# RWKV-7 loop on TensorE, ScalarE and VectorE: the steps in another order, with the inverse one turn and the state two turns behind the projections

## The chip, the cores and the metric

One Trainium2 chip, all eight NeuronCores. Each core computes one prompt sequence of 2048 own tokens and 16 of the 128 decode rows; the cores exchange nothing. The metric is the device time in microseconds of the slowest core. "TensorE" is PE, "VectorE" DVE, "ScalarE" ACT in the rows.

## What is computed

Two trunk layers, a Conformer convolution layer and an RWKV-7 layer, each followed by an MLP with a squared ReLU. The change is in the RWKV-7 layer. Its core is this recurrence over the tokens (the state S is 64 x 64 for each of 16 heads):

```
def _wkv7_step(S, inp):
    r_t, w_t, k_t, v_t, kk_t, a_t = inp
    sa = jnp.einsum('bhvk,bhk->bhv', S, -kk_t)
    S = (S * w_t[:, :, None, :] + sa[..., None] * (kk_t * a_t)[:, :, None, :]
         + v_t[..., None] * k_t[:, :, None, :])
    y = jnp.einsum('bhvk,bhk->bhv', S, r_t)
    return S, y
```

r, k and v are products of the shifted, mixed, normalised input with 1024 x 1024 weights; the decay w, the rate a and the gate g come from low-rank products; kk is k scaled and normalised per head; the output is normalised per head, a bonus term is added, and it is gated and multiplied by w_o.

## The kernel before

A core handles its 2112 columns in three groups of 704. For each group it runs load, convolution layer, MLP 0, the RWKV layer, MLP 1 and the final norm. In the RWKV layer a front part makes the mixed inputs, and then a loop goes over 11 chunks of 64 tokens (T = 64, NCH = 11). After the loop comes the product with w_o (L876).

In a chunk the recurrence is solved in closed form. The steps come in three families.

- The a stage: the projections `a_k`, `a_v`, `a_r` (64 matmuls of 128x128 by 64 columns each, L597), the small low-rank products `a_w2`, `a_a2`, `a_g2` (L591), the sums of squares `a_ks`, the f32 broadcast `a_ki` (L672), the bonus `a_bon` (L680), and the flip of v `a_vt`. ScalarE turns w2 into the log decay (ea, eb, ew), VectorE runs the prefix sum `a_cs` over it (L1624), ScalarE takes the exponentials (e1, pc, e2), and VectorE builds the scaled operands rt, kt, at, bt and the rest.
- The b stage: the flip of kt and bt (`b_flip`, step T), five blocks of products between the operands (N, NT, Arb, Aak, Ark, each 16 matmuls of 64x64, L548), masked by VectorE, and then the inverse of a unit triangular 64 x 64 matrix by five levels. Level lv squares M and its transpose MT on TensorE, ScalarE copies both back (L1049), TensorE multiplies MT into R, and VectorE adds the product to R (R1 to R4, and RF from R5). Level lv needs the copies of level lv - 1.
- The c stage: W and U (TensorE, copied back by ScalarE as Wb and Ub), the new state S (Sa, Sm on VectorE, Sbf on ScalarE), the output Y, its head norm (ctr, an f32 matmul of 512 columns, L810; sq; var; gl; gr) and z0 to z3 on VectorE, which write the gated output.

Each engine has its own program with the steps in an order written out by hand in its `rwkv(g)` (TensorE L821, ScalarE L1265, VectorE L1828), and an engine executes its list strictly in order. `run(step, g, i)` emits a step only where 0 <= i < 11. All steps of one engine and family add to one semaphore; a `Seq` (L300 to L325) gives the order of its steps, so that a step can wait for a count. Before, the a and b stages and W of chunk i stand in one turn of the loop, and R5, U, S, Y and the rest of the c stage of chunk i - 1 in that turn too.

The PSUM banks are shared in a fixed order: bank 1 for k, v, g2, ki; bank 2 for w2, a2, ks, vt, bon; bank 0 for r; bank 3 for T, Aak and M; bank 4 for N, Arb and MT; bank 5 for NT, Ark and R; bank 6 for W, Y, var; bank 7 for U, S, ctr. Each use waits for the reader of the use before (`bank_free`). kb, tok and the IB buffers are double, gT, PCc and bonb triple.

Of the kernel before, what the change touches and what calls it, by code (L numbers as in the profile page):

```python
# [16 lines left out]
NCH = 11  # L17
# [70 lines left out]
def build():  # L88
# [29 lines left out]
    def seq(name, names):  # L118
        return Seq(st.enter_context(nc.semaphore(name)), names)
# [84 lines left out]
    T = 64  # L204
# [22 lines left out]
    Wb = b16(8, T)  # L227
# [161 lines left out]
    def tensor_program(pe):  # L389
# [306 lines left out]

# [3 lines left out]
        def b_N(g, i):  # L700
            c = g * NCH + i
            w.wait_ge(*ACT2.at(c - 1, "MT5"))
            w.wait_ge(*DVE1.at(c, "at"))
            w.wait_ge(*DVE1.at(c, "bt"))
            if c == 0:
                w.wait_ge(*DVEF.at(0, "bt"))
            blocks(4, [(kbt(c)[1], xk[:, :, cols(i)])]).then_inc(*PE2.step(c, "N"))

        def b_NT(g, i):
            c = g * NCH + i  # L710
            w.wait_ge(*DVE2.at(c - 1, "RF"))
            w.wait_ge(*DVE1.at(c, "at"))
            w.wait_ge(*DVE1.at(c, "bt"))
            if c == 0:
                w.wait_ge(*DVEF.at(0, "bt"))
            blocks(5, [(xk[:, :, cols(i)], kbt(c)[1])]).then_inc(*PE2.step(c, "NT"))

        def b_Aak(g, i):
            c = g * NCH + i
            w.wait_ge(*ACT2.at(c, "tok"))  # L720
            w.wait_ge(*DVE1.at(c, "kt"))
            w.wait_ge(*DVE1.at(c, "at"))
            if c == 0:
                w.wait_ge(*DVEF.at(0, "bt"))
            blocks(3, [(kbt(c)[0], xk[:, :, cols(i)])]).then_inc(*PE2.step(c, "Aak"))

        def b_Arb(g, i):
            c = g * NCH + i
            w.wait_ge(*DVE2.at(c, "N"))
            w.wait_ge(*DVE1.at(c, "bt"))  # L730
            w.wait_ge(*DVE1.at(c, "rt"))
            if c == 0:
                w.wait_ge(*DVEF.at(0, "bt"))
            blocks(4, [(kbt(c)[1], xr[:, :, cols(i)])]).then_inc(*PE2.step(c, "Arb"))

        def b_Ark(g, i):
            c = g * NCH + i
            w.wait_ge(*DVE2.at(c, "NT"))
            w.wait_ge(*DVE1.at(c, "kt"))
            w.wait_ge(*DVE1.at(c, "rt"))  # L740
            if c == 0:
                w.wait_ge(*DVEF.at(0, "bt"))
            blocks(5, [(kbt(c)[0], xr[:, :, cols(i)])]).then_inc(*PE2.step(c, "Ark"))

        def b_M(g, i, lv):
# [74 lines left out]

        def rwkv(g):  # L821
            front(g)
            for i in range(NCH + 1):
                run(a_w2, g, i)
                run(b_R, g, i - 1, 5)
                run(a_a2, g, i)
                run(a_k, g, i)
                run(c_U, g, i - 1)
                run(a_v, g, i)
                run(a_ks, g, i)  # L830
                run(c_S, g, i - 1)
                run(a_g2, g, i)
                run(a_r, g, i)
                run(a_ki, g, i)
                run(a_vt, g, i)
                run(c_Y, g, i - 1)
                run(c_ctr, g, i - 1)
                run(b_NT, g, i)
                run(b_N, g, i)
                run(b_flip, g, i)  # L840
                run(c_var, g, i - 1)
                run(b_Arb, g, i)
                run(a_bon, g, i)
                run(b_Aak, g, i)
                run(b_Ark, g, i)
                run(b_MT, g, i, 1)
                run(b_M, g, i, 1)
                run(c_W, g, i)
                run(b_MT, g, i, 2)
                run(b_R, g, i, 1)  # L850
                run(b_M, g, i, 2)
                run(b_MT, g, i, 3)
                run(b_M, g, i, 3)
                run(b_R, g, i, 2)
                run(b_MT, g, i, 4)
                run(b_R, g, i, 3)
                run(b_M, g, i, 4)
                run(b_MT, g, i, 5)
                run(b_R, g, i, 4)
            if g == 0:  # L860
                sample()
            w.wait_ge(WSEM["Wo"], 16 * (g + 1))
# [71 lines left out]
    def scalar_program(act):  # L934
# [330 lines left out]
        def rwkv(g):  # L1265
            front(g)
            if g == 0:
                w.wait_ge(O_SHS, 16)
            for i in range(NCH + 1):
# [5 lines left out]
                run(a_k32, g, i)  # L1275
                run(a_ksq, g, i)
                run(a_e1, g, i)
                run(a_a32, g, i)
                run(a_pc, g, i)
                run(a_e2, g, i)  # L1280
                run(c_Ub, g, i - 1)
                run(a_vT, g, i)
                run(a_gT, g, i)
                run(a_kl, g, i)
                run(a_ki, g, i)
                run(a_vtok, g, i)
                run(c_yT, g, i - 1)
                run(c_Sbf, g, i - 1)
                run(c_sq, g, i - 1)
                run(b_tok, g, i)  # L1290
                run(c_gl, g, i - 1)
                run(c_gr, g, i - 1)
                run(b_MT, g, i, 1)
                run(b_M, g, i, 1)
                run(c_Wb, g, i)
                run(b_MT, g, i, 2)
                run(b_M, g, i, 2)
                run(b_MT, g, i, 3)
                run(b_M, g, i, 3)
                run(b_M, g, i, 4)  # L1300
                run(b_MT, g, i, 4)
                run(b_MT, g, i, 5)

        def sample():
            for h in range(2):
# [38 lines left out]
    def vector_program(dve):  # L1344
# [483 lines left out]
        def rwkv(g):  # L1828
            front(g)
            if g == 0:  # L1830
                w.wait_ge(O_SHS, 16)
            for i in range(NCH + 1):
                run(b_R, g, i - 1, 4)
                run(b_R, g, i - 1, 5)
                run(a_cs, g, i)
                run(a_u1, g, i)
                run(a_u2, g, i)
                run(a_k2, g, i)
                run(a_kmax, g, i)
                run(a_kt, g, i)  # L1840
                run(c_Sa, g, i - 1)
                run(c_Sm, g, i - 1)
                run(a_rt, g, i)
                run(a_kk, g, i)
                run(a_b, g, i)
                run(a_at, g, i)
                run(a_bt, g, i)
                run(a_rk, g, i)
                run(b_N, g, i)
                run(b_NT, g, i)  # L1850
                run(b_Arb, g, i)
                run(b_Aak, g, i)
                run(b_Ark, g, i)
                run(b_R0, g, i)
                run(a_bonv, g, i)
                run(b_R, g, i, 1)
                run(c_z0, g, i - 1)
                run(c_z1, g, i - 1)
                run(b_R, g, i, 2)
                run(a_bon, g, i)  # L1860
                run(b_R, g, i, 3)
                run(c_z2, g, i - 1)
                run(c_z3, g, i - 1)
# [344 lines left out]
```

## Time and profile before

| | us |
|---|---|
| median of 3 runs | 3216.08 |
| lowest, highest | 3141.51, 3270.47 |
| the profiled run | 3153.69 |
| span of its slowest core | 3152.1 |
| spans of its eight cores | 3090.8 to 3152.1 |

| engine, slowest core | busy us | share of the span |
|---|---|---|
| TensorE matmul | 2482.1 | 79% |
| TensorE weight load | 1768.9 | 56% |
| VectorE | 1542.8 | 49% |
| ScalarE | 1087.6 | 35% |
| GpSimd | 130.7 | 4% |

The shares are means over stages of very different kind. The MLPs and the convolution are dense matmul work; the RWKV loop is many short steps on three engines. What a change of the loop is worth is read from the loop's own windows.

### The profile page before, as it was taken

The page shows a single profiled execution, that of the slowest core. Times are in us where ns is not written, and L with a number is a line of the kernel's source. Part 1 is how long each engine was busy: PE and PEld are TensorE (multiplying, and loading weights), DVE is VectorE, ACT ScalarE, POOL GpSimd, SP SyncE. Part 2 cuts the span into 40 slices and gives each one's busy share as a digit, 9 for nine tenths or more (in the row PEclk, how much of TensorE's full clock was granted, in tenths as well). Part 3 has the DMA queues.
Part 4 walks back from the last instruction along what each step waited for, and adds up shares of the span by engine and source line. Part 5 has one row for each costly group of instructions (what it writes and reads, how often), then busy time and mean ns, then how long its engine had stood idle before and what let it go on. Part 6 is the DMA issues. An engine that isn't in the chain of part 4 may idle for free.

```text
span 3152.1 us, 80529 instructions; the slowest of 8 cores (3090.8 to 3152.1 us)
## 1 busy us (share of the span) xinstructions
PE 2482.1 (79%) x34259; PEld 1768.9 (56%) x34292; DVE 1542.8 (49%) x2794; ACT 1087.6 (35%) x1879; POOL 130.7 (4%) x170
## 2 busy tenths in 40 slices
PE   4877795777779958799577777986879958777798
PEld 2544463676746645466376764654546537666465
DVE  3344206666644643475766664323354176666332
ACT  2133204555533021430455552212143135555221
POOL 0001000000010000000000000000000000000000
PEclk9988787778769979999778777997989968877799
DMA  9218608000078255260700016625425170002641
GB/s 115 30 28 112 103 1 122 3 3 3 3 126 121 61 135 89 34 107 30 121 3 3 3 33 109 103 37 119 67 43 80 8 114 4 3 3 50 104 68 37
DMA packets 147640, 184.40 MB, mean 59 GB/s; under 512 B 19446, under 2 KB 100598, under 8 KB 147255
## 3 DMA queue, kind: packets, MB, share of 16 engines
q0 software_dynamic: 129216, 147.86, 31.1%
q1 hardware_dynamic: 18071, 31.39, 4.2%
q8 instruction: 276, 4.52, 0.6%
q14 instruction: 77, 0.63, 0.1%
HBM read 313.45 MB, written 15.73 MB: 104 GB/s over the span
## 4 chain that ended last, share of the span: by engine, by line
PE 65%; DVE 9%; DMA 9%; issue 8%; ACT 8%; SPq 1%; DVEq 0%; ACTq 0%; POOL 0%; POOLq 0%
PE ps L528 15%; PE ps L517 12%; PE ps L548 9%; PE ps L597 7%; PE ps L449 7%; DMA ring<-w_in 4%; ACT A L1049 4%; PE ps L435 3%; PE ps L810 2%; PE ps L876 2%; DVE A L1563 2%; PE ps L672 2%; DVE A L1364 2%; PE ps L501 1%; DVE A L1606 1%
## 5 line engine op out<-in xcount | busy, mean ns | idle before, releaser
L548 PE MATMUL ps<-A 64*64 64x64 bf16 x12144 | 353.2, 208 | 183.1 <-ACT A L1049 104.6
L528 PE MATMUL ps<-A 128*128 128x352 bf16 (+1 forms) x3072 | 477.1, 320 | 0.0
L548 PEld LDWEIGHTS ps<-A 64*64 64x64 bf16 x12144 | 312.3, 123 | 252.3 <-issue 246.3
L517 PE MATMUL ps<-A,ring 128*128 128x352 bf16 (+1 forms) x2304 | 378.1, 329 | 51.4 <-DMA ring<-w_in 32.8
L528 PEld LDWEIGHTS ps<-A 128*128 128x128 bf16 x3072 | 306.2, 100 | 169.7
L1463 DVE TENSOR_TENSOR A<-ps,A 128x352 bf16<-128x352 f32 (+1 forms) x384 | 201.9, 526 | 294.2 <-ACT A L1039 291.8
L517 PEld LDWEIGHTS ps<-A,ring 128*128 128x128 bf16 x2304 | 233.9, 102 | 194.4 <-issue 58.8
L1049 ACT ACTIVATE A<-ps 128x512 bf16<-128x512 f32 (+1 forms) x429 | 245.8, 596 | 228.6 <-PE ps L548 144.3
L1039 ACT ACTIVATE A<-ps 128x352 f32<-128x352 f32 (+1 forms) x384 | 178.7, 465 | 373.7 <-DVE A L1463 239.2
L597 PE MATMUL ps<-A 128*128 128x64 bf16 x6336 | 251.2, 209 | 32.7 <-ACT A L1141 32.4
L597 PEld LDWEIGHTS ps<-A 128*128 128x128 bf16 x6336 | 241.5, 109 | 36.0 <-issue 35.7
L949 ACT ACTIVATE A<-hT 128x1408 bf16<-128x1408 f32 (+1 forms) x60 | 79.1, 1371 | 466.6 <-DVE hT L1469 389.4
L449 PE MATMUL ps<-A 128*128 128x352 bf16 x1488 | 227.7, 313 | 0.2 <-ACT A L969 0.2
L1563 DVE TENSOR_TENSOR A<-ps,A 128x512 bf16<-128x512 f32 x231 | 159.2, 689 | 126.7 <-PE ps L548 119.5
L1469 DVE TENSOR_TENSOR hT<-ps,hT 128x352 f32<-128x352 f32 x96 | 50.5, 526 | 335.8 <-PE ps L528 335.7
L1373 DVE TENSOR_TENSOR A<-identb,cT 128x3968 bf16<-128x3968 bf16 x24 | 103.0, 4290 | 222.2 <-PE ps L449 222.2
L449 PEld LDWEIGHTS ps<-A 128*128 128x128 bf16 x1488 | 145.1, 98 | 80.1 <-issue 0.4
L435 PE MATMUL ps<-A,ring 128*128 128x352 bf16 x768 | 137.9, 339 | 61.1 <-DVE A L1405 33.2
L1563 DVE TENSOR_TENSOR A<-A 128x512 f32<-128x512 f32 (+2 forms) x256 | 170.0, 668 | 13.4 <-DVE A L1563 1.4
L435 PEld LDWEIGHTS ps<-A,ring 128*128 128x128 bf16 x768 | 78.5, 105 | 117.0 <-issue 70.6
L517 PE MATMUL ps<-A 128*128 128x352 bf16 (+1 forms) x768 | 118.5, 316 | 10.6 <-DMA A<-w_in 10.6
L1364 DVE SCALAR_TENSOR_TENSOR A<-hT,cT,A 128x352 bf16<-128x352 f32 (+3 forms) x192 | 96.5, 580 | 46.5 <-ACT A L957 46.5
(219 smaller groups left out, 2827.2 us busy)
## 6 DMA issues: line engine op xcount, KB each, us to landing
A<-w_out POOLq DMA_DIRECT2D x48, 1024.0 KB, 20.4
ring<-w_in POOLq DMA_DIRECT2D x36, 1024.0 KB, 10.1
ring<-w_pw POOLq DMA_DIRECT2D x24, 512.0 KB, 7.5
A<-w_in POOLq DMA_DIRECT2D x12, 1024.0 KB, 11.6
A<-xp SPq DMA_DIRECT2D x15, 512.0 KB, 4.3
y_p<-A SPq DMA_DIRECT2D x15, 512.0 KB, 2.8
ring<-w_pw POOLq DMA_DIRECT2D x6, 1024.0 KB, 9.2
A<-w_r POOLq DMA_DIRECT2D x3, 2048.0 KB, 24.1
```

The lines of the kernel that those rows point to most:

```text
L435: ins = pe.matmul(ps[ba + half][:, 0:TW], lhsT=W[:, k, half * 256 + (j % 2) * 128:half * 256 + (j % 2) * 128 + 128], rhs=hnb[:, k, tile(t) ...
L449: ins = pe.matmul(ps[6 + t][:, 0:TW], lhsT=dg[j % 2][:, tap, :], rhs=gluj[j % 2][:, t * TW + tap:t * TW + tap + TW], start=(tap == 0), sto ...
L517: ins = pe.matmul(ps[n % 8][:, 0:width(g, l, t)], lhsT=W[:, k, (f % 4) * 128:(f % 4) * 128 + 128], rhs=mhn[:, k, tw(g, l, t)], start=(k == ...
L528: ins = pe.matmul(ps[n % 8][:, 0:width(g, l, t)], lhsT=wo[:, f, o * 128:(o + 1) * 128], rhs=hid[:, f, tw(g, l, t)], start=(f == 0), stop=( ...
L548: ins = pe.matmul(ps[b][q, j * 64:(j + 1) * 64], lhsT=L[q, j, :], rhs=Rr[q, j, :], start=(pi == 0), stop=(pi == len(pairs) - 1))
L597: ins = pe.matmul(ps[b][:, o * 64:(o + 1) * 64], lhsT=Wt[:, k, o * 128:(o + 1) * 128], rhs=x[:, k, cols(i)], start=(k == 0), stop=(k == 7))
L1039: act.activation(out=rl[n % 2][:, 0:width(g, l, t)], in_=ps[n % 8][:, 0:width(g, l, t)], func=AF.Relu).then_inc(*ACTM.step(r * 64 + n, "n"))
L1049: return act.activation(out=out, in_=v3(ps[b][:], k), func=AF.Copy)
L1364: ins = dve.scalar_tensor_tensor(out=dst[:, k, cl], in0=hT[:, k, cl], scalar=cv(grow, k), in1=nrsb[t][:, 0:nw(n, t)], op0=ALU.mult, op1=AL ...
L1373: dve.tensor_tensor(out=dg[j % 2], in0=identb[:].unsqueeze(1).to_broadcast([128, 31, 128]), in1=cT[:, j, R_WDW:R_WDW + 31].unsqueeze(2).to ...
L1463: dve.tensor_tensor(out=hid[:, f, tw(g, l, t)], in0=ps[n % 8][:, 0:width(g, l, t)], in1=rl[n % 2][:, 0:width(g, l, t)], op=ALU.mult).then_ ...
L1563: return dve.tensor_tensor(out=out, in0=in0, in1=in1, op=op)
```

## The change

The order of the steps changes in all three lists, and the loop runs 13 turns in place of 12. In turn i the a stage still works on chunk i. The b stage (flips, N to Ark, levels 1 to 4, R1 to R4) and W now work on chunk i - 1; MT5, R5, U, S, Y, ctr and var work on chunk i - 2. On VectorE, N, NT and Arb keep the index i but stand at the end of the turn, and R5 (RF) at its end with index i - 1. The a stage's steps change places among themselves too. The `Seq` lists are rewritten to the new order, and in the first chunk, where padding columns are cleared, the waits name the memset that is now the last (`at`, before `bt`). No step is added, removed or changed in size. No buffer is added. The diff, with the removed lines of the loops left out (the kernel's functions above show them); the second hunk of the waits stands for six alike:

```diff
--- before.py
+++ after.py
@@ -297,9 +297,9 @@
-    PE1 = seq("pe_a", ["w2", "a2", "k", "v", "ks", "g2", "r", "ki", "vt", "bon"])
-    ACT1 = seq("act_a", ["ea", "eb", "ew", "aa", "ab", "k32", "ksq", "e1", "a32", "pc", "e2", "vT", "gT", "kl", "ki", "vtok"])
-    DVE1 = seq("dve_a", ["cs", "u1", "u2", "k2", "kmax", "kt", "rt", "kk", "b", "at", "bt", "rk", "bonv", "bon"])
+    PE1 = seq("pe_a", ["w2", "k", "a2", "v", "ks", "r", "g2", "vt", "ki", "bon"])
+    ACT1 = seq("act_a", ["ea", "eb", "ksq", "k32", "ew", "aa", "ab", "a32", "vT", "e1", "pc", "e2", "kl", "ki", "gT", "vtok"])
+    DVE1 = seq("dve_a", ["cs", "u1", "u2", "kmax", "k2", "rt", "rk", "kt", "kk", "bonv", "b", "bt", "at", "bon"])
@@ -311,15 +311,15 @@
-    PE2 = seq("pe_b", ["NT", "N", "T", "Arb", "Aak", "Ark", "MT1", "M1", "MT2", "R1", "M2", "MT3", "M3", "R2", "MT4", "R3", "M4", "MT5", "R4", "R5"])
-    ACT2 = seq("act_b", ["tok", "MT1", "M1", "MT2", "M2", "MT3", "M3", "M4", "MT4", "MT5"])
-    DVE2 = seq("dve_b", ["N", "NT", "Arb", "Aak", "Ark", "R0", "R1", "R2", "R3", "R4", "RF"])
+    PE2 = seq("pe_b", ["N", "T", "NT", "Arb", "Aak", "Ark", "MT1", "M1", "R1", "MT2", "M2", "R2", "MT3", "M3", "R3", "MT4", "M4", "R4", "MT5", "R5"])
+    ACT2 = seq("act_b", ["tok", "MT1", "M1", "MT2", "M2", "MT3", "M3", "MT4", "M4", "MT5"])
+    DVE2 = seq("dve_b", ["N", "NT", "Arb", "Aak", "R0", "Ark", "R1", "R2", "R3", "R4", "RF"])
-    ACT3 = seq("act_c", ["Wb", "Ub", "yT", "Sbf", "sq", "gl", "gr"])
+    ACT3 = seq("act_c", ["Wb", "Ub", "yT", "sq", "Sbf", "gl", "gr"])
-    DVEF = seq("dve_first", ["hn", "xx", "kt", "rt", "at", "bt", "f0", "f1", "f2", "f3", "f4", "f5"])
+    DVEF = seq("dve_first", ["hn", "xx", "rt", "kt", "bt", "f0", "f1", "f2", "f3", "f4", "f5", "at"])
@@ -688,7 +688,7 @@
...
             if c == 0:
-                w.wait_ge(*DVEF.at(0, "bt"))
+                w.wait_ge(*DVEF.at(0, "at"))
             if i == 0:
...
@@ -820,43 +820,43 @@
...
+            for i in range(NCH + 2):
+                run(b_MT, g, i - 2, 5)
                 run(a_w2, g, i)
+                run(a_k, g, i)
+                run(b_R, g, i - 2, 5)
+                run(b_N, g, i - 1)
                 run(a_a2, g, i)
+                run(b_flip, g, i - 1)
+                run(c_U, g, i - 2)
+                run(b_NT, g, i - 1)
+                run(b_Arb, g, i - 1)
                 run(a_v, g, i)
+                run(b_Aak, g, i - 1)
                 run(a_ks, g, i)
+                run(b_Ark, g, i - 1)
+                run(c_S, g, i - 2)
+                run(b_MT, g, i - 1, 1)
+                run(c_Y, g, i - 2)
+                run(b_M, g, i - 1, 1)
+                run(a_r, g, i)
+                run(b_R, g, i - 1, 1)
+                run(b_MT, g, i - 1, 2)
+                run(b_M, g, i - 1, 2)
                 run(a_g2, g, i)
+                run(a_vt, g, i)
+                run(c_ctr, g, i - 2)
+                run(b_R, g, i - 1, 2)
+                run(b_MT, g, i - 1, 3)
+                run(b_M, g, i - 1, 3)
                 run(a_ki, g, i)
+                run(c_var, g, i - 2)
+                run(b_R, g, i - 1, 3)
                 run(a_bon, g, i)
+                run(b_MT, g, i - 1, 4)
+                run(b_M, g, i - 1, 4)
+                run(c_W, g, i - 1)
+                run(b_R, g, i - 1, 4)
...
@@ -1266,40 +1266,40 @@
...
+            for i in range(NCH + 2):
                 run(a_ea, g, i)
                 run(a_eb, g, i)
+                run(a_ksq, g, i)
+                run(a_k32, g, i)
                 run(a_ew, g, i)
                 run(a_aa, g, i)
+                run(b_tok, g, i - 1)
                 run(a_ab, g, i)
+                run(c_Ub, g, i - 2)
+                run(a_a32, g, i)
+                run(a_vT, g, i)
                 run(a_e1, g, i)
                 run(a_pc, g, i)
+                run(b_MT, g, i - 1, 1)
+                run(b_M, g, i - 1, 1)
                 run(a_e2, g, i)
+                run(c_yT, g, i - 2)
                 run(a_kl, g, i)
                 run(a_ki, g, i)
+                run(b_MT, g, i - 1, 2)
+                run(b_M, g, i - 1, 2)
+                run(a_gT, g, i)
                 run(a_vtok, g, i)
+                run(c_sq, g, i - 2)
+                run(b_MT, g, i - 1, 3)
+                run(b_M, g, i - 1, 3)
+                run(c_Sbf, g, i - 2)
+                run(c_gl, g, i - 2)
+                run(b_MT, g, i - 1, 4)
+                run(b_M, g, i - 1, 4)
+                run(c_gr, g, i - 2)
+                run(b_MT, g, i - 1, 5)
+                run(c_Wb, g, i - 1)
...
@@ -1829,38 +1829,38 @@
...
+            for i in range(NCH + 2):
+                run(a_cs, g, i)
+                run(b_Aak, g, i - 1)
+                run(b_R0, g, i - 1)
+                run(a_u1, g, i)
+                run(b_Ark, g, i - 1)
+                run(a_u2, g, i)
+                run(a_kmax, g, i)
+                run(a_k2, g, i)
+                run(c_Sa, g, i - 2)
+                run(b_R, g, i - 1, 1)
+                run(a_rt, g, i)
+                run(a_rk, g, i)
+                run(c_Sm, g, i - 2)
+                run(b_R, g, i - 1, 2)
+                run(a_kt, g, i)
+                run(a_kk, g, i)
+                run(b_R, g, i - 1, 3)
+                run(a_bonv, g, i)
+                run(a_b, g, i)
                 run(b_R, g, i - 1, 4)
+                run(a_bt, g, i)
+                run(a_at, g, i)
+                run(a_bon, g, i)
+                run(c_z0, g, i - 2)
                 run(b_R, g, i - 1, 5)
                 run(b_N, g, i)
+                run(c_z1, g, i - 2)
                 run(b_NT, g, i)
+                run(c_z2, g, i - 2)
                 run(b_Arb, g, i)
+                run(c_z3, g, i - 2)
...
```

## Rows read from the trace of the kernel before

**Rows 1.** The page: its first line, and the group of small matmuls.

```profile
span 3152.1 us, 80529 instructions; the slowest of 8 cores (3090.8 to 3152.1 us)
...
L548 PE MATMUL ps<-A 64*64 64x64 bf16 x12144 | 353.2, 208 | 183.1 <-ACT A L1049 104.6
```

**Rows 2.** Windows: all three loops summed; one period, with clock, DMA share, GB/s last.

```profile
sum 1100.00, PE 822.55 PEld 726.05 DVE 675.52 ACT 599.73 POOL 13.40; mean PE 274.18 PEld 242.02 DVE 225.17 ACT 199.91 POOL 4.47
...
1802.14:1833.22 31.08, 24.43 (x731) 21.41 (x730) 20.34 (x38) 17.90 (x34) 0.00 (x0) 0.83 0.01 4
```

**Rows 3.** Timeline of VectorE: start, us, line, operation, [idle before]. L1624 is the prefix sum.

```profile
1554.13 1.56 DVE L1624 TENSOR_TENSOR_SCAN A<-onesf,A 128x64 f32<-128x64 f32 x8 [4.42 <-ACT A L1105]
...
1565.80 0.68 DVE L1563 TENSOR_TENSOR A<-A 128x512 bf16<-128x512 f32 x1
...
1844.50 0.69 DVE L1563 TENSOR_TENSOR A<-A,ps 128x512 f32<-128x512 f32 x1 [1.21 <-PE ps L672]
1845.29 0.69 DVE L1563 TENSOR_TENSOR A<-A 128x512 f32<-128x512 f32 x1
1845.90 0.68 DVE L1685 SCALAR_TENSOR_TENSOR A<-A 128x512 bf16<-128x512 f32 x1
...
1867.23 1.56 DVE L1624 TENSOR_TENSOR_SCAN A<-onesf,A 128x64 f32<-128x64 f32 x8 [0.32 <-ACT A L1105]
```

**Rows 4.** Timeline of TensorE within one period, pieces with x16 and more mostly.

```profile
1823.88 0.94 PE L548 MATMUL ps<-A 64*64 64x64 bf16 x48 [0.33 <-ACT A L1049]
1825.72 1.15 PE L548 MATMUL ps<-A 64*64 64x64 bf16 x48 [0.89 <-ACT A L1049]
...
1832.53 3.36 PE L597 MATMUL ps<-A 128*128 128x64 bf16 x64
...
1837.22 2.03 PE L597 MATMUL ps<-A 128*128 128x64 bf16 x64 [0.96 <-ACT A L1141]
1839.17 0.40 PE L658 MATMUL ps<-A,Ekk 128*16 128x64 bf16 x8
...
1842.40 1.99 PE L672 MATMUL ps<-A,Bkk 16*128 16x64 f32 x16
...
1846.55 2.05 PE L810 MATMUL ps<-ring,ctr 128*128 128x512 f32 x2 [1.02 <-ACT ring L1049]
1848.53 1.06 PE L548 MATMUL ps<-A 64*64 64x64 bf16 x32
```

**Rows 5.** Windows in that period; PEclk, DMA share and GB/s stand last.

```profile
1831.50:1835.50 4.00, 3.90 (x81) 3.83 (x82) 2.26 (x9) 2.56 (x5) 0.00 (x0) 0.57 0.01 4
1835.50:1845.50 10.00, 9.04 (x284) 8.52 (x281) 5.66 (x10) 5.44 (x12) 0.00 (x0) 1.00 0.02 3
1845.50:1852.50 7.00, 5.50 (x110) 3.83 (x111) 4.27 (x7) 3.58 (x6) 0.00 (x0) 0.52 0.01 2
```

**Rows 6.** Timeline of ScalarE, the copy and the square of k.

```profile
1835.99 0.60 ACT L1049 ACTIVATE A<-ps 128x512 f32<-128x512 f32 x1 [1.66 <-PE ps L597]
1836.48 0.59 ACT L1141 ACTIVATE A<-ps 128x512 bf16<-128x512 f32 x1
```

**Rows 7.** Timeline of TensorE at the second loop's edges: w2(0), w2(10), NT(10), w_o.

```profile
1550.82 0.39 PE L591 MATMUL ps<-A 66*128 66x64 bf16 x8 [0.70 <-ACT A L1081]
...
1864.33 0.61 PE L591 MATMUL ps<-A 66*128 66x64 bf16 x8
...
1882.51 1.06 PE L548 MATMUL ps<-A 64*64 64x64 bf16 x32
...
1916.78 13.38 PE L876 MATMUL ps<-A 128*128 128x352 bf16 x75 [6.37 <-DVE A L1563]
```

**Rows 8.** Windows of the first MLP's output part, and of the MLP after the loop.

```profile
380.00:480.00 100.00, 100.00 (x556) 60.26 (x555) 11.17 (x22) 5.43 (x8) 0.00 (x0) 0.81 0.00 1
980.00:1100.00 120.00, 120.00 (x806) 78.72 (x805) 71.52 (x121) 20.31 (x40) 5.24 (x6) 1.00 0.38 70
```

More of the change, by code:

```diff
@@ L705, in b_N @@
             if c == 0:
-                w.wait_ge(*DVEF.at(0, "bt"))
+                w.wait_ge(*DVEF.at(0, "at"))
             blocks(4, [(kbt(c)[1], xk[:, :, cols(i)])]).then_inc(*PE2.step(c, "N"))
@@ L714, in b_NT @@
             if c == 0:
-                w.wait_ge(*DVEF.at(0, "bt"))
+                w.wait_ge(*DVEF.at(0, "at"))
             blocks(5, [(xk[:, :, cols(i)], kbt(c)[1])]).then_inc(*PE2.step(c, "NT"))
@@ L723, in b_Aak @@
             if c == 0:
-                w.wait_ge(*DVEF.at(0, "bt"))
+                w.wait_ge(*DVEF.at(0, "at"))
             blocks(3, [(kbt(c)[0], xk[:, :, cols(i)])]).then_inc(*PE2.step(c, "Aak"))
@@ L732, in b_Arb @@
             if c == 0:
-                w.wait_ge(*DVEF.at(0, "bt"))
+                w.wait_ge(*DVEF.at(0, "at"))
             blocks(4, [(kbt(c)[1], xr[:, :, cols(i)])]).then_inc(*PE2.step(c, "Arb"))
@@ L741, in b_Ark @@
             if c == 0:
-                w.wait_ge(*DVEF.at(0, "bt"))
+                w.wait_ge(*DVEF.at(0, "at"))
             blocks(5, [(kbt(c)[0], xr[:, :, cols(i)])]).then_inc(*PE2.step(c, "Ark"))
@@ L822, in rwkv @@
             front(g)
-            for i in range(NCH + 1):
+            for i in range(NCH + 2):
+                run(b_MT, g, i - 2, 5)
                 run(a_w2, g, i)
-                run(b_R, g, i - 1, 5)
+                run(a_k, g, i)
+                run(b_R, g, i - 2, 5)
+                run(b_N, g, i - 1)
                 run(a_a2, g, i)
-                run(a_k, g, i)
-                run(c_U, g, i - 1)
+                run(b_flip, g, i - 1)
+                run(c_U, g, i - 2)
+                run(b_NT, g, i - 1)
+                run(b_Arb, g, i - 1)
@@ L829, in rwkv @@
                 run(a_v, g, i)
+                run(b_Aak, g, i - 1)
                 run(a_ks, g, i)
-                run(c_S, g, i - 1)
-                run(a_g2, g, i)
-                run(a_r, g, i)
-                run(a_ki, g, i)
[L835 to L842, printed above, removed]
@@ L843, in rwkv @@
-                run(a_bon, g, i)
[L844 to L857, printed above, removed]
@@ L858, in rwkv @@
-                run(b_MT, g, i, 5)
-                run(b_R, g, i, 4)
+                run(b_Ark, g, i - 1)
[7 more added lines that the diff above has]
+                run(b_M, g, i - 1, 2)
+                run(a_g2, g, i)
+                run(a_vt, g, i)
+                run(c_ctr, g, i - 2)
@@ L1268, in rwkv @@
                 w.wait_ge(O_SHS, 16)
-            for i in range(NCH + 1):
+            for i in range(NCH + 2):
                 run(a_ea, g, i)
                 run(a_eb, g, i)
+                run(a_ksq, g, i)
+                run(a_k32, g, i)
                 run(a_ew, g, i)
                 run(a_aa, g, i)
+                run(b_tok, g, i - 1)
                 run(a_ab, g, i)
-                run(a_k32, g, i)
-                run(a_ksq, g, i)
+                run(c_Ub, g, i - 2)
+                run(a_a32, g, i)
+                run(a_vT, g, i)
                 run(a_e1, g, i)
-                run(a_a32, g, i)
                 run(a_pc, g, i)
+                run(b_MT, g, i - 1, 1)
+                run(b_M, g, i - 1, 1)
                 run(a_e2, g, i)
-                run(c_Ub, g, i - 1)
-                run(a_vT, g, i)
-                run(a_gT, g, i)
+                run(c_yT, g, i - 2)
                 run(a_kl, g, i)
                 run(a_ki, g, i)
+                run(b_MT, g, i - 1, 2)
+                run(b_M, g, i - 1, 2)
+                run(a_gT, g, i)
                 run(a_vtok, g, i)
[L1287 to L1302, printed above, removed]
+                run(c_sq, g, i - 2)
[8 more added lines that the diff above has]
+                run(c_Wb, g, i - 1)
         def sample():
@@ L1831, in rwkv @@
                 w.wait_ge(O_SHS, 16)
-            for i in range(NCH + 1):
+            for i in range(NCH + 2):
[18 more added lines that the diff above has]
+                run(a_b, g, i)
                 run(b_R, g, i - 1, 4)
+                run(a_bt, g, i)
+                run(a_at, g, i)
+                run(a_bon, g, i)
+                run(c_z0, g, i - 2)
                 run(b_R, g, i - 1, 5)
[L1835 to L1848, printed above, removed]
                 run(b_N, g, i)
+                run(c_z1, g, i - 2)
                 run(b_NT, g, i)
+                run(c_z2, g, i - 2)
                 run(b_Arb, g, i)
[L1852 to L1863, printed above, removed]
+                run(c_z3, g, i - 2)
             if g == 0:
```

## The prediction

> **What bounds the kernel now.** I read the page first, for the span and the engines' shares [rows 1], then the windows over the three RWKV loops, then inside one loop the timeline of each engine, and last the granted clock in short windows. The profiled core takes 3152.1 us and the three loops hold 1100 us of it, mean 366.7 [rows 2]. In none of them is an engine full: TensorE is busy 274 of 366.7 us, VectorE 225, ScalarE 200. So the loop is bound by order, not by an engine. From chunk 0 to chunk 10 the prefix sum of VectorE goes from 1554.13 to 1867.23, ten periods of 31.3 us [rows 3], while VectorE works 20.34 us and ScalarE 17.90 us of such a period [rows 2].
>
> TensorE shows why. The levels of the triangular inverse stand next to each other: MT2, R1, M2 start at 1823.88, the next three at 1825.72, with 0.94 us of work per 1.84 us [rows 4]; the rest is the trip to ScalarE and back. Added up over a period I count some 6.6 us of such gaps; three of them are in the rows (0.89, 0.96 and 1.02 us). The second loss is the clock. It is granted at 1.00 (2.4 GHz) from 1835.5 to 1845.5, where the projections are dense, and near 0.5 (1.2 GHz) after the sparse levels and after ki and Y [rows 5]. The same 64 matmuls then take 3.36 us (k) against 2.03 us (v) [rows 4].
>
> **What TensorE has to do per chunk.** At the high clock: k, v and r 1.95 us each, from v's start to the next step (5.9); ki 1.9; 27 blocks of 16 small matmuls at (0.94 - 0.20) / 3 = 0.25 us (6.8; the 27 are counted from the code, 5 for the attention blocks, 14 for the levels, 8 for W, U, S, Y, since the trace lacks some records); flips 0.75, five small products 1.25, ctr and var about 1.2 (ctr is 2.05 us at the low clock, halved). Sum 17.8 us. At the low clock: 3.3 x 3 + 2 + 27 x 0.43 + about 6.5 = 30 us, where 0.43 is (1.06 - 0.20) / 2 [rows 4].
>
> **The change part by part.** No instruction is added, removed or resized; only the places in the three lists move, and the loop runs one more turn. ScalarE's and VectorE's work stays. The distance between stages grows: the b stage works on chunk i-1 and the c stage on i-2, so the a stage of chunk i no longer sits in front of its own inverse. What this buys I get by walking the new lists by hand through a steady turn, with prices from the rows: a VectorE step blocks its queue for 0.61 us (1845.29 to 1845.90) and releases others after 0.69, a dependent one starts 0.79 later [rows 3]; a ScalarE step blocks 0.49 and lasts 0.60 [rows 6]; TensorE's last result is out 0.2 us after its step's slot [rows 1] and its reader starts 0.11 later (ki ends at 1844.39, kk starts at 1844.50); a reader's end releases TensorE 0.15 us later (ksq ends at 1837.07, v starts at 1837.22) [rows 3, 4, 6].
>
> Set t = 0 where TensorE starts MT5 of chunk 1, while A = 3, B = 2, C = 1. High clock first. w2(3) 0.25, k(3) 0.5 to 2.5 covers ScalarE's MT5; R5(1) 2.5, N(2) 2.7, a2, flip to 3.75. U(1) waits for VectorE's RF(1) at 3.35, so 4.2. v(3) 5.05 to 7.0 covers tok and Ub. Aak, ks, Ark, S, MT1, Y follow without a gap to 9.7. M1(2) waits for VectorE's Aak(2), which now stands behind the prefix sum (7.6 to 9.2): 10.0, a gap of 0.4. r(3) 10.3 to 12.2 covers ScalarE's level 1. R1, MT2, M2, g2, vt to 13.5; ctr 13.6 to 14.6; R2, MT3, M3 to 15.4; ki(3) 15.4 to 17.3 covers sq and level 3; var, R3, bon, MT4, M4 to 18.5; W 19.05, R4 19.3 to 19.55, and the next MT5 waits for ScalarE's M4 at 19.8. The turn takes 19.8 us. TensorE idles some 2 us of it and VectorE hardly at all: about 19.2 us of queue slots (28 x 0.61 + 1.57 + 0.2 + 0.34). So at the high clock VectorE becomes the bound.
>
> Now the clock. Between r's end and the next k there are 8 us without a dense projection, only f32 ki, ctr and small blocks; it was after such a stretch (ki, Y) that the grant fell at 1845.5, and it came back during 3 us of k [rows 5]. So I let it be low from about 18 to about 4 in the next turn. Then k takes 3.3 instead of 1.95, R5's result comes at 5.0 instead of 3.35 and VectorE, which has RF in its queue there, stands still for 1.65 us; MT4, M4, W and R4 at the low clock cost another 0.7. I take T = 22.2 us per turn. Ends: 19.8 (no low clock) and 27 (TensorE low for about 60% of the turn, 0.6 x 30 + 0.4 x 17.8 = 25, plus 2 of waits).
>
> Edges, from the second group. First turn: w2(0) at 1550.82 to the end of bt(0) at 1566.5, which frees the buffer for ea(1): 15.8 us [rows 3, 7]; the next turn has no c stage, 20 us taken. Eight turns follow to w2(10), then one more to N(10), plus 2 us since N stands behind k there. From NT(10) at 1882.51 to the output projection at 1916.78 it was 34.3 us [rows 7], a chain with nothing beside it, and I leave it. A group is 15.8 + 20 + 8T + (T + 2) + 34.3 = 72.1 + 9T. With T = 22.2 it is 271.9, against 366.7: 94.8 saved, 284 in three groups. The extra drain is in this: NT(10) came 18.2 us after w2(10) [rows 7] and now comes 24 us after it, 6 us lost per group. Against the profiled 3152.1 us (the run took 3153.7) the sum is 2868. Loads are not moved ahead of anything: the w_out loads wait for the last r, k, v, which now stand some 58 us ahead of the output projection, before 42 to 52.
>
> The runs shown go from 3141.5 to 3270.5, median 3216.1, so the profiled run is 2% under the median. A saving of 9.0% gives 2858 on the fastest and 2926 on the median. I say 2885.
>
> **The limiter.** In the first MLP the grant is 0.81 for 100 us, while from 980 to 1100 it is 1.00 at equally full TensorE; the matmuls then take 100 / 556 = 180 ns against 120 / 806 = 149 ns [rows 8]. Inside the loops the windows show only 0.5 and 1.00. The Trainium skill, TensorE: Matmul & The Clock Gate, Part 1, says that dense matmuls on three or more cores of a die bring the clock to 13/16 for all of them. The trace agrees for the MLP's first part and not for the later one. By that rule a denser loop would itself lose clock, and by its 13/16 TensorE's 17.8 us would be an estimated 21.9.
>
> **Rivals.** (1) The clock stays high, VectorE is the bound: T = 19.8, 250.3 per group, 2803. For it: TensorE would be 90% occupied; against it: f32 ki and ctr with small blocks let it fall before. (2) The grant of 0.81 seen in the MLP also comes in the loop: 17.8 x 180 / 149 = 21.5 us of TensorE plus 2 to 2.5 of waits, T = 24, 288 per group, 2916. Against it: no loop window shows 0.81. (3) The clock is low for more of the turn, or in-order lists wait more than walked (each list now holds three chunks, and a late ScalarE step holds VectorE's and so TensorE's): T = 25 to 27, 2945 to 2997. (4) No change: TensorE low all the time, 30 + 1.8 of waits, T = 31.8, 358 per group, 3127; it needs T over 30.4. Against it: a turn has 6 us of dense projections, spread. (5) Slower: the three lists lock step. VectorE's R1 to RF stand between steps of the a stage, each behind a TensorE product that itself waits for ScalarE's copy; if each of the ten hand-overs showed the full 1.84 us of today's levels, T = 19.8 + 18.4 = 38, 3x(72.1 + 342) = 1242, 3294. It decides from T = 35.1 on (63 us lost). Against it: in my walk each hand-over has a projection or other steps over it.
>
> **How the numbers follow.** Main case (T 21 to 23.3, 2830 to 2930 with the runs' spread) 0.58; rival 1 0.13; rival 2 0.10; rival 3 0.12; no change 0.04; slower 0.03. Range: down to rival 1 (2803, less a little for the fastest run) and up to T = 27 (2997) with part of the 2% of the median: 2790 to 3020. A measurement tells about 2% from no change. Faster 0.93, same 0.04, slower 0.03.
>
> **What would show it.** The prefix sum's starts 22 us apart; VectorE busy 20 of these 22; TensorE's gaps between level steps gone, the largest left before U (RF) and M1 (Aak); k near 3.3 us, v and r near 2.0; the low grant once a turn, around R4 to k, where it is now twice; the tail from the last NT to the output projection still about 34 us; everything outside the loops unchanged. I am wrong if v and r are slow too (rival 3 or 4), if k is fast (rival 1), or if VectorE idles more than 3 us a turn.

## The result, and the profile after

The changed kernel takes 2943.9 us in the median of 4 runs (2926.5 to 2989.8), against 3189.4 us for the kernel before, now 4 runs. The ratio of the two is 0.932 with a 95% interval from 0.921 to 0.943. A second measurement gave 0.933 (0.929 to 0.937). The forecast was 2885 us in a range of 2790 to 3020: the direction is right, the saving of the profiled execution (3152.1 to 2945.9, 206 us) is smaller than the 284 us of my sum. The ratios compare only fast executions: in some executions of a kernel the cores of one die or of both run at a lower granted clock and take some per cent longer.

The first line of the page and its group of small matmuls, after:

```profile
span 2945.9 us, 80757 instructions; the slowest of 8 cores (2878.8 to 2945.9 us)
...
L548 PE MATMUL ps<-A 64*64 64x64 bf16 x12144 | 328.5, 202 | 69.4 <-issue 52.8
```

The idle time in front of these matmuls fell from 183.1 us, most of it put down to ScalarE's copies [rows 1], to 69.4, most of it put down to "issue": TensorE waited for nothing that the profile shows. The windows of the kernel after, its three loops summed, and then all that lies outside them (columns as in [rows 2]):

```profile
sum 898.00, PE 745.12 PEld 660.38 DVE 644.39 ACT 572.78 POOL 13.41; mean PE 248.37 PEld 220.13 DVE 214.80 ACT 190.93 POOL 4.47
...
sum 2048.00, PE 1659.11 PEld 1042.78 DVE 867.38 ACT 487.76 POOL 117.18; mean PE 414.78 PEld 260.70 DVE 216.84 ACT 121.94 POOL 29.30
```

and the outside of the kernel before:

```profile
sum 2052.00, PE 1659.53 PEld 1042.83 DVE 867.31 ACT 487.89 POOL 117.29; mean PE 414.88 PEld 260.71 DVE 216.83 ACT 121.97 POOL 29.32
```

So the loops went from 1100 to 898 us and hold 202 of the 206 us; outside them nothing moved. VectorE's and ScalarE's busy time in the loops changed little (675.5 to 644.4 and 599.7 to 572.8 us); the time that went is TensorE's waiting and part of its slow clock (busy 822.6 to 745.1 us with the same matmuls).

The waits of TensorE in the second loop, kernel before and then kernel after (us in total, times, the longest):

```profile
PE ps L548 <- ACT A L1049: 34.9, 41, 1.3
PE ps L548 <- DVE A L1563: 18.7, 34, 2.6
PE ps L810 <- ACT ring L1049: 11.3, 11, 1.0
PE ps L597 <- ACT A L1141: 10.4, 11, 1.4
PE ps L548 <- issue: 6.8, 5, 2.3
```

```profile
PE ps L548 <- issue: 24.0, 22, 5.0
PE ps L597 <- issue: 10.3, 12, 1.7
PE ps L548 <- ACT A L1049: 3.7, 9, 1.0
PE ps L672 <- issue: 3.1, 1, 3.1
PE ps L548 <- DVE A L1563: 1.5, 2, 1.1
PE ps L597 <- ACT A L1049: 1.2, 1, 1.2
...
PE ps L810 <- ACT ring L1049: 1.0, 1, 1.0
```

The four kinds of waiting that the order had to cover (the first four rows of before) are covered: like for like, 75 us became 7. In their place stand 37 us of "issue" (the three rows shown). The prefix sum of VectorE, at chunks 0, 2 and 10 of the second loop, shows the turns:

```profile
1480.51 1.57 DVE L1624 TENSOR_TENSOR_SCAN A<-onesf,A 128x64 f32<-128x64 f32 x8 [4.07 <-ACT A L1105]
...
1518.89 1.56 DVE L1624 TENSOR_TENSOR_SCAN A<-onesf,A 128x64 f32<-128x64 f32 x8
...
1713.53 1.55 DVE L1624 TENSOR_TENSOR_SCAN A<-onesf,A 128x64 f32<-128x64 f32 x8
```

The first two turns take 19.2 us each, the other eight 24.3 on average; in all three loops the six turns from chunk 2 to chunk 8 average 24.1 us, where before they were 31.3.

What an "issue" gap is can be read in the timeline of TensorE there (rows between these, with x2 pieces, are left out):

```profile
1612.47 0.82 PE L548 MATMUL ps<-A 64*64 64x64 bf16 x41 [0.44 <-issue]
1613.23 2.04 PE L597 MATMUL ps<-A 128*128 128x64 bf16 x64
1615.20 0.44 PE L548 MATMUL ps<-A 64*64 64x64 bf16 x16
1615.57 0.31 PE L658 MATMUL ps<-A,Ekk 128*16 128x64 bf16 x5
1616.45 0.25 PE L658 MATMUL ps<-A,Ekk 128*16 128x64 bf16 x3 [0.57 <-issue]
...
1620.19 0.28 PE L548 MATMUL ps<-A 64*64 64x64 bf16 x5 [1.41 <-issue]
1620.40 2.04 PE L597 MATMUL ps<-A 128*128 128x64 bf16 x64
1622.37 0.95 PE L548 MATMUL ps<-A 64*64 64x64 bf16 x48
1623.25 0.41 PE L591 MATMUL ps<-A 128*128 128x64 bf16 x8
1624.17 0.44 PE L556 MATMUL ps<-identb,A 64*64 64x64 bf16 x16 [0.52 <-issue]
```

A gap falls in the middle of a step (the eight matmuls of ks are cut 5 and 3), where no semaphore is waited for, and the gaps stand 3.7 to 4.0 us apart. Between the first two lie 41 + 64 + 16 + 5 = 126 matmuls, between the third and fourth 5 + 64 + 48 + 8 = 125. With their weight loads and a few waits that is 256 instructions. The DMA queue that brings TensorE's instructions shows the same size: in the second loop of the changed kernel

```profile
q8 instruction: 64, 1.05, 1.4%
```

64 packets for 1.05 MB, 16 KB each, one per 4.7 us of loop; the 8041 matmuls and 8042 weight loads of the loop are 251 a packet. The reading that I tested, theory S: a block of 256 instructions comes no sooner than some 3.7 us after the one before, and where TensorE needs less than that for a block, it stands.

The DMA records of the same trace show it directly. Over the stretch of the timeline above (1608 to 1626, slices of 0.45 us) almost nothing else is moved, and each 36 is one such packet:

```profile
GB/s 0 0 0 0 36 0 0 0 0 0 0 0 36 0 0 0 0 0 0 0 0 36 0 0 0 0 0 0 0 36 18 0 0 0 0 0 0 0 0 0
```

The four packets end at 1610.91, 1615.13, 1618.65 and 1622.66, and TensorE's four gaps end 1.56, 1.32, 1.54 and 1.51 us later. It is so everywhere: each of the 108 "issue" gaps in the three loops ends 1.2 to 2.0 us after an instruction packet of this queue has ended, as do the 15 in the loops of the kernel before (1.2 to 1.6). So these gaps are TensorE waiting for its next instructions. The 3.7 us fall into three parts: after each of these gaps TensorE works for 1.1 to 1.4 us before the next packet starts (after the fourth 3.1 us, with no gap behind it), the packet takes 1.0 to 1.4 us, and 1.3 to 1.6 us pass from its end to the next instruction. The shortest distance between the starts of two packets in the loops is 3.3 us.

### The profile page after: what moved, and what is told of

Read it like the earlier page. It is cut to its first block, busy times and chain, and to the rows that moved or that the text cites. A ratio compares the mean times of both kernels' runs of the same rounds, so it can differ in the third digit from the quotient of the medians.

```text
span 2945.9 us, 80757 instructions; the slowest of 8 cores (2878.8 to 2945.9 us)
## 1 busy us (share of the span) xinstructions
PE 2404.2 (82%) x34292; PEld 1703.2 (58%) x34292; DVE 1511.8 (51%) x2794; ACT 1060.5 (36%) x1879; POOL 130.6 (4%) x170
## 4 chain that ended last, share of the span: by engine, by line
PE 70%; issue 9%; DMA 9%; DVE 8%; ACT 4%; POOL 0%; DVEq 0%; ACTq 0%; SPq 0%; POOLq 0%
PE ps L528 16%; PE ps L517 13%; PE ps L548 10%; PE ps L449 8%; PE ps L597 7%; DMA ring<-w_in 5%; PE ps L435 3%; PE ps L672 2%; PE ps L876 2%; DVE A L1364 2%; DMA A<-xp 2%; PE ps L501 1%; PE ps L810 1%; DVE A L1606 1%; PE ps L591 1%
## 5 line engine op out<-in xcount | busy, mean ns | idle before, releaser
L528 PEld LDWEIGHTS ps<-A 128*128 128x128 bf16 x3072 | 305.6, 99 | 168.6
L548 PE MATMUL ps<-A 64*64 64x64 bf16 x12144 | 328.5, 202 | 69.4 <-issue 52.8
L548 PEld LDWEIGHTS ps<-A 64*64 64x64 bf16 x12144 | 289.0, 117 | 122.5 <-issue 111.5
L1049 ACT ACTIVATE A<-ps 128x512 bf16<-128x512 f32 (+1 forms) x429 | 238.7, 595 | 191.7 <-PE ps L548 163.1
L597 PE MATMUL ps<-A 128*128 128x64 bf16 x6336 | 222.8, 198 | 28.6 <-issue 24.9
L597 PEld LDWEIGHTS ps<-A 128*128 128x128 bf16 x6336 | 208.6, 101 | 34.9 <-issue 32.0
L1563 DVE TENSOR_TENSOR A<-ps,A 128x512 bf16<-128x512 f32 x231 | 153.3, 687 | 135.9 <-PE ps L548 132.6
L449 PEld LDWEIGHTS ps<-A 128*128 128x128 bf16 x1488 | 145.4, 98 | 80.3 <-issue 0.3
## 6 DMA issues: line engine op xcount, KB each, us to landing
A<-w_out POOLq DMA_DIRECT2D x48, 1024.0 KB, 20.7
```

Of the source, the lines that this page charges most:

```text
L449: ins = pe.matmul(ps[6 + t][:, 0:TW], lhsT=dg[j % 2][:, tap, :], rhs=gluj[j % 2][:, t * TW + tap:t * TW + tap + TW], start=(tap == 0), sto ...
L528: ins = pe.matmul(ps[n % 8][:, 0:width(g, l, t)], lhsT=wo[:, f, o * 128:(o + 1) * 128], rhs=hid[:, f, tw(g, l, t)], start=(f == 0), stop=( ...
L548: ins = pe.matmul(ps[b][q, j * 64:(j + 1) * 64], lhsT=L[q, j, :], rhs=Rr[q, j, :], start=(pi == 0), stop=(pi == len(pairs) - 1))
L597: ins = pe.matmul(ps[b][:, o * 64:(o + 1) * 64], lhsT=Wt[:, k, o * 128:(o + 1) * 128], rhs=x[:, k, cols(i)], start=(k == 0), stop=(k == 7))
L1049: return act.activation(out=out, in_=v3(ps[b][:], k), func=AF.Copy)
L1563: return dve.tensor_tensor(out=out, in0=in0, in1=in1, op=op)
```

## The experiments

Of each kernel I give the ratio to the kernel before on the same chip, and from its profile the three loops together, the mean turn (chunk 2 to 8, from the prefix sum's starts) and the "issue" time of the three loops (from the waits). In the rows with wide projections and with lighter VectorE part of the arithmetic is wrong or left out, as said below.

| kernel | ratio (95%) | loops us | turn us | issue us |
|---|---|---|---|---|
| before | 1 | 1100 | 31.3 | 21 |
| changed | 0.932 (0.921 to 0.943) | 898 | 24.1 | 106 |
| changed, again | 0.933 (0.929 to 0.937) | 896 | 24.4 | 112 |
| wide projections, changed | 0.916 (0.912 to 0.920) | 843 | 22.0 | 71 |
| wide projections, before | 1.003 (1.000 to 1.006) | 1110 | 31.7 | 28 |
| ki in bf16, changed | 0.926 (0.922 to 0.930) | 873 | 23.1 | 126 |
| distance only | 1.011 (1.006 to 1.017) | 1132 | 31.0 | 21 |
| more instructions, changed | 0.985 (0.973 to 0.997) | 1067 | 29.9 | 45 |
| more instructions, before | 1.053 (1.043 to 1.064) | 1279 | 36.6 | 21 |
| lighter VectorE, changed | 0.930 (0.919 to 0.941) | 898 | 24.4 | 117 |
| w_out late, changed | 0.937 (0.919 to 0.955) | 865 | 24.5 | 76 |
| ki in bf16, two waits less | 0.923 (0.919 to 0.926) | 868 | 23.2 | 137 |

**Fewer instructions for the same columns.** In both kernels `proj` was made as

```diff
-            for o in range(8):
+            n = 1 if i == NCH - 1 else 2
+            for o in range(0, 8, n):
                 for k in range(8):
-                    ins = pe.matmul(ps[b][:, o * 64:(o + 1) * 64], lhsT=Wt[:, k, o * 128:(o + 1) * 128], rhs=x[:, k, cols(i)],
+                    ins = pe.matmul(ps[b][:, o * 64:(o + n) * 64], lhsT=Wt[:, k, o * 128:(o + 1) * 128], rhs=x[:, k, i * T:(i + n) * T],
```

> The changed kernel, but k, v and r are made with half as many matmuls of twice the columns: 32 of 128 columns over this and the next chunk's inputs in place of 64 of 64 columns (the last chunk of a group stays as it was), so the projections' values are wrong while their columns streamed stay the same. It takes 96 of some 731 matmuls and their weight loads out of a chunk. Theory S (TensorE's instructions arrive no faster than about 256 in 4 us, and this now sets the turn): the turn falls from 24.2 us to about 21 to 22, the idle time that waits for nothing visible in a loop from 33 to under 15 us, the kernel by 70 to 90 us, ratio to before about 0.905. Theory W (the turn is set by waits between the in-order lists, whatever TensorE's instruction count): turn 23.7 to 24.2, kernel within 15 us of the changed one, ratio about 0.93.

> The same halving of the projection matmuls in the kernel before (values wrong in the same way). Theory S: supply did not bind there, since TensorE waited 35 us a loop for ScalarE and 18 for VectorE; only the 6 to 7 us of unexplained idle time a loop can go, so 0 to 20 us of the kernel, ratio 0.993 to 1.00. Theory W: 0. If instead it falls by 3% or more, fewer instructions pay even where TensorE waits, and S says nothing about the change.

In the changed kernel the turn fell by 2.1 us to 22.0, the loops by 55 us, the issue time by a third. A projection's time hardly changed (1614.69 to 1616.58, 1.89 us, against 1.95), and there are 7 blocks fewer in the second loop:

```profile
1614.69 1.96 PE L598 MATMUL ps<-A 128*128 128x128 bf16 x32
1616.58 0.44 PE L548 MATMUL ps<-A 64*64 64x64 bf16 x16
...
q8 instruction: 57, 0.93, 1.5%
```

In the kernel before the same edit gave nothing. Theory W falls: with the same lists, waits and columns, the number of instructions moved the time, and only where TensorE is no longer held up by its partners. Of the 55 us, 35 are issue time; TensorE's busy time in the loops fell too, from 745 to 721 us, and how that splits between the clock and the gaps' edges was not measured. The size was 47 us between the profiled runs (2947.7 and 2900.7; about 50 by the ratios) where S said 70 to 90, and 22 to 26 us of issue time a loop remained where it said under 15. A likely reason, not tested: the projections' blocks were not the ones that starve most, as each 64 of their pairs take 2 us anyway; it is the blocks of small matmuls, which this edit leaves alone.

**TensorE's own time.**

```diff
-    Bkk = sb("Bkk", [16, 8, 128], F32)
+    Bkk = sb("Bkk", [16, 8, 128], BF16)
-    kq = b16(8, T); vT = b16(8, T); inv = f32(T)
+    kq = b16(8, T); vT = b16(8, T); inv = b16(2 * T)[:, 0:T]
```

> The changed kernel with the broadcast of the head norms (ki) in bf16 in place of f32: one pass in place of two, so some 1.4 us less TensorE time but only 16 fewer instructions of some 1500 per chunk. Values are rounded to bf16 there. Theory S: the turn falls by 16/1500, 0.26 us, the kernel by about 8 us. Theory T (TensorE's own time sets the turn): it falls by 1.4 us, the kernel by about 40 us, ratio about 0.92 to before.

The turn fell by 1.0 us, the loops by 25, and the issue time rose by 20. It lies between the two theories (0.26 and 1.4 us a turn). ki was a slow stretch in which the next block could come in; without it part of its 1.4 us comes back as waiting for instructions. So supply is no mere rate that sets the turn alone; a turn is TensorE's own time plus what the short blocks miss.

**The distance without the interleaving.** In all three lists of the kernel before, each b step and W got i - 1 for i and each other c step and R5 (and VectorE's R4) i - 2 for i - 1, for example

```diff
-                run(b_MT, g, i, 1)
-                run(b_M, g, i, 1)
-                run(c_W, g, i)
-                run(b_MT, g, i, 2)
+                run(b_MT, g, i - 1, 1)
+                run(b_M, g, i - 1, 1)
+                run(c_W, g, i - 1)
+                run(b_MT, g, i - 1, 2)
```

> The kernel before with its order within a turn untouched, but with the b stage and W on chunk i - 1 and the c stage on i - 2, 13 turns. Theory I (the gain comes from standing other work between the levels of the inverse): the levels still stand next to each other, so the period stays 30 to 31.5 us and each loop pays one more drain of 10 to 20 us; ratio 1.01 to 1.02. Theory D (the distance itself frees the engines): period 24 to 27 us, ratio 0.94 to 0.97.

Theory I, on the number: turn 31.0, one drain more per loop, 1.1% slower. The timeline has the levels 1.8 us apart as in [rows 4]:

```profile
1727.49 0.94 PE L548 MATMUL ps<-A 64*64 64x64 bf16 x48 [0.70 <-ACT A L1049]
1729.33 1.06 PE L548 MATMUL ps<-A 64*64 64x64 bf16 x48 [0.89 <-ACT A L1049]
1731.09 1.49 PE L548 MATMUL ps<-A 64*64 64x64 bf16 x48 [0.70 <-ACT A L1049]
```

Distance is what allows other work between the levels; by itself it only costs the drain (the turns in which a loop runs empty). The reverse, the new order inside a turn without the distance, was not run, so what the a stage's own new order adds is not shown apart.

**More instructions.** Both kernels got, in `blocks`,

```diff
+                    if j % 2 and par:
+                        for _ in pairs:
+                            pe.wait_ge(*DVE0.at(0, "init"))
```

> The changed kernel with 108 more instructions on TensorE's queue per chunk, each a wait for a semaphore that was reached long before, set among the small matmuls; no matmul is added. Theory S (instruction supply, a block of 256 instructions in about 3.7 to 4 us when TensorE is ready early): 108 of some 1490 more, 4.6 more blocks in a loop of 64, turn up by 1 to 1.7 us, kernel by 30 to 55 us, idle time without a visible cause up. Theory W (waits between the lists set the turn): the extra instructions cost only their own decoding in TensorE's slack; under 0.3 us per turn, kernel within 10 us.

> The same 108 instructions per chunk in the kernel before, where TensorE stands waiting for ScalarE and VectorE and the instructions come in meanwhile. Theory S: 0 to 15 us, ratio 1.000 to 1.005. If it rises by as much as the changed kernel does, it is the cost of the added waits themselves and says nothing of supply.

The turns rose by 5.8 and 5.3 us, where both theories had at most 1.7: neither had a price for a wait that is long reached. The kernel before rose nearly as much, so this says nothing of supply: it shows the cost of the waits themselves, 5.8 / 108 = 54 ns and 5.3 / 108 = 49 ns each, though every one was reached long before. Part of that is a lower granted clock (the loops' mean went from 0.88 to 0.82, and from 0.79 to 0.68). One thing fits S all the same: in the changed kernel the issue time fell from 106 to 45 us although 14 more blocks had to come, since TensorE now needed longer for each.

**VectorE.** Three steps (u2, z1 and the bias of bon) work on one column of each block in place of 64, so most of their arithmetic is left out; for example

```diff
-            tt(zt, zt, cb8(R_GNG), ALU.mult).then_inc(*DVE3.step(c, "z1"))
+            tt(zt[:, :, 0:1], zt[:, :, 0:1], cb8(R_GNG, 1), ALU.mult).then_inc(*DVE3.step(c, "z1"))
```

> The changed kernel with three VectorE steps of each chunk (u2, z1 and the bias part of bon) cut to one column per block, which leaves part of their arithmetic out; it takes some 1.5 us of VectorE's queue per turn, and no step, wait or TensorE instruction changes. The prediction's walk (VectorE is full at the high clock): turn down by 1.2 to 1.5 us, kernel by 35 to 45 us. Theory S: VectorE has room, the turn falls by 0 to 0.4 us, the kernel by 0 to 12 us.

The loops stayed at 898 us, although VectorE's busy time in the second went from 214 to 198 us. The bound that my walk reached at the high clock is not the one that holds at 24 us.

**The loads beside the drain.** In GpSimd's list the six loads of w_out went behind the wait for z3 and the first two w_in loads:

```diff
-                for q in range(6):
-                    w.wait_ge(*PE1.at(last, "rkv"[q // 2]))
-                    wout_load(g, l, q)
                 w.wait_ge(*DVE3.at(last, "z3"))
                 win_load(g, l, 0)
                 win_load(g, l, 1)
+                for q in range(6):
+                    wout_load(g, l, q)
```

> The changed kernel with the six early w_out loads held back until the loop's last VectorE step. In the changed kernel the last turns of a loop, while these loads run, show idle gaps of TensorE without a visible cause of up to 5 us. Theory S with contention (a block of instructions comes later when the 16 engines are full): those long gaps go, each loop is 8 to 15 us shorter, the idle time without cause falls from 33 to 39 to about 22 us; MLP 1 gives back 10 us or more, since its weights come later. If the gaps are not a matter of the loads, the loop stays at 296 to 303 us and the kernel only gets slower.

The loops got 33 us shorter, 11 each, and the issue time fell by 30. From the last prefix sum of the second loop to the w_o product it was 48.2 us in place of 65.8. The waits in that tail, of the changed kernel and then of this one:

```profile
PE ps L548 <- issue: 10.6, 4, 5.0
PE ps L672 <- issue: 3.1, 1, 3.1
PE ps L597 <- issue: 1.7, 1, 1.7
```

```profile
PE ps L548 <- issue: 2.1, 3, 1.1
PE ps L597 <- issue: 1.1, 1, 1.1
```

What lies outside the loops gave back 51 us (2099 in place of 2048), in MLP 1 of the first group with a wait of 22.2 us for its first weights, and the kernel is not faster: 0.937 against 0.932, with intervals that overlap. The loads are the cause of the long gaps; that another place for them pays is not shown. The packets show how they act. The one that ends the gap of 5.0 us took 0.9 us, no longer than others, but it started 6.3 us after TensorE had resumed from the gap before it, while the 16 DMA engines were full; in the steady turns it is mostly 1.1 to 1.7. With the loads moved no "issue" gap in the loops is longer than 2 us.

**A version below both.** The last pair ran side by side:

```diff
-            w.wait_ge(*bank_free("v", c))
-            w.wait_ge(*ACT1.at(c, "k32"))
+            w.wait_ge(*ACT1.at(c, "k32"))
+            w.wait_ge(*bank_free("v", c))
```

(and in `b_R`, Ark named before R0), beside ki in bf16.

> The changed kernel once more, beside the next one on the same chip: ratio 0.925 to 0.94 to before, turn 24 us, 33 to 39 us of idle time without a visible cause per loop. It is the reference for the last comparison.

> The changed kernel with ki in bf16 (as in the third run) and two of TensorE's waits per chunk folded into later ones on the same semaphore (k32 named before ksq, Ark before R0). By the third run ki is worth about 1 us a turn; by the two padded kernels a reached wait costs about 50 ns, so 0.1 us a turn. Theory S with steps' own cost: 22.9 to 23.1 us a turn, kernel 25 to 35 us below the changed one, ratio to it 0.988 to 0.992. If supply alone set the turn it would be 0.3 us a turn, 10 us.

It stands at 0.923 of before, 0.923 / 0.933 = 0.989 of the changed kernel, 28 us less in the loops. The ratio is as expected, the turn of 23.2 us just above the 22.9 to 23.1. What the two waits add to ki is too small to tell.

## Why the prediction was right, and where its steps missed

The direction, the place (loops only) and the reason (the levels' round trips covered by projections) hold: 75 us of engine waits in a loop became 7, and the distance alone gave nothing. The number is inside the range, but outside the main case (T 21 to 23.3, 2830 to 2930). The turn of rival 2 (24 us) and the time of rival 3 (from 2945) are met, the mechanism of neither: that the range held rests in part on rivals which did not happen. (Rival 3 at T = 25 adds up to 2943.) Four steps were off and partly cancelled.

- **The turn, 22.2 predicted, 24.1 measured.** From 1590 to 1690 in the second loop, 4.15 turns, TensorE stood 13.4 us for "issue" and 0.8 for ScalarE, which is 3.2 and 0.2 us a turn. The rest of the turn is thus 24.1 - 3.4 = 20.7 us, where I had summed 17.8, at a mean clock of 0.98 in that window. A step of 16 small matmuls takes a slot of 0.29 to 0.37 us in the changed kernel (48 in 0.88, 16 in 0.37), not 0.25: I priced it inside a run without the waits in front of each step, and the padded kernels show about 50 ns for each of those. My 2 us of engine waits were 0.2. The 3.2 us for instructions were in no term; the waits of the kernel before show 6 to 7 us of "issue" in each loop, and I did not ask what it was.
- **The clock.** I let it fall once a turn, from R4 to k, for some 8 us, at a price of 2.4 us. The six turns from chunk 2 to 8, by loop, with the granted clock third from the end:

```profile
578.20:722.60 144.40, 131.24 (x4416) 117.62 (x4417) 116.06 (x230) 103.05 (x200) 0.00 (x0) 0.93 0.02 4
1518.90:1662.90 144.00, 127.69 (x4419) 113.84 (x4420) 116.14 (x230) 103.59 (x201) 0.00 (x0) 0.96 0.02 4
2470.70:2615.60 144.90, 132.95 (x4457) 119.14 (x4454) 115.81 (x229) 102.21 (x200) 0.00 (x0) 0.92 0.02 4
```

  It still fell, in 13 of these 18 turns, for 3 to 7 us and mostly just ahead of k: about where I put it, but shorter. Where no gap cuts it, k takes 2.0 us, as v, except in the two turns where the low stretch reaches into it (3.6). A loop's mean went from 0.79 to 0.88; the longest low stretches are in the first turns and the drain. The turn is 24.1 us at 0.92 as at 0.96, so the dips are not what made it long. Two of my signs of being wrong are there: k is fast, and VectorE idles 4.6 us a turn ((144.00 - 116.14) / 6), not under 3. The second speaks against rival 1 too, whose bound VectorE was not: taking 16 us of its work out of a loop changed nothing.
- **The limiter.** The rule from the Trainium skill, TensorE: Matmul & The Clock Gate, Part 1, would have put the denser loop at 13/16. TensorE is busy 128 of 144 us in the second row above, while all eight cores run the same loop, and the grant is 0.96; in the clock records of all eight cores the three loops hold only 1.00 and 0.50. So there it did not bite.
- **The edges.** At the points that I had summed, the starts of w2(0), w2(2), w2(10) and w_o in the second loop:

```profile
1476.43 0.39 PE L591 MATMUL ps<-A 66*128 66x64 bf16 x8 [0.71 <-ACT A L1081]
...
1512.26 0.61 PE L591 MATMUL ps<-A 66*128 66x64 bf16 x8
...
1704.75 0.61 PE L591 MATMUL ps<-A 66*128 66x64 bf16 x8
...
1779.34 1.92 PE L876 MATMUL ps<-A 128*128 128x352 bf16 x6 [4.95 <-DVE A L1563]
```

  The first two turns are 35.8 us here and 35.3 in the mean of the three loops, as predicted (15.8 + 20). From w2(10) to w_o it is 74.6 us here and 71.7 in the mean, where my T + 2 + 34.3 was 58.5. I had left the loads out, since they are not moved; but the drain now lies beside them with two stages in it instead of one, and each late block of instructions is on its chain.

Together, of the 27.5 us between 271.9 and the mean loop of 299.4 us: 14.8 are the eight turns (192.4 in place of 177.6), 13.2 the drain, and -0.5 the front. In the three loops that is the 82 us by which the sum was too low; the upper part of the range was made for turns of this length, though for another reason (a low clock).

The Trainium skill, Runtime: NRT & Kernel Launch, Instruction fetch mechanics, states that instructions are streamed in 16 KiB blocks of 256 and that crossing a block boundary is mostly hidden. The trace agrees on the block (16 KB a packet, 126 matmuls between gaps). On the cost it differs here: 106 us of the loops' 898 are such gaps, each ending 1.2 to 2.0 us behind a packet, and the measurement decides.

Still open: why a packet starts only 1.1 us or more after TensorE has resumed, and what passes in the 1.3 to 1.6 us behind it. I did not vary anything on the path of the instructions but the load beside it, and the padded pair, meant as a second test, could not tell.

## What to carry to other kernels

Stages of a pipeline gain nothing from being further apart unless the order then puts long matmul steps between the short dependent ones; the extra drain is the price. Once the waits are covered, count instructions: a stream of small matmuls has a floor of its own, per instruction and per wait, that busy time and column counts do not show. Read "issue" in the waits as a term of the sum, and look at which large loads run beside a latency-bound drain.

## What was new of the hardware

TensorE's instructions come in blocks of 16 KB, and with short matmuls (64 columns, 126 of them and their weight loads a block) it stood for them 106 us of the loops' 898; the packets' starts are 3.3 us apart at the least, 3.6 to 4.0 in the stretch shown. With the 16 DMA engines full one gap was 5.0 us, because the packet started late and not because it took longer (0.9 us). A wait that is long satisfied costs TensorE about 50 ns, the lower clock that comes with it included. Halving the projections' matmuls at equal columns left their time alone (1.89 against 1.95 us) and was worth 2.1 us a turn, though nothing in the kernel before.
